# SSD mixer of a hybrid encoder on one core: silu as one ScalarE operation with its own table, in place of tanh and a VectorE operation

## The chip, the cores and the metric

The kernel runs on one core of a Trainium2 chip. Four compute engines of that core work side by side, each through its own list of instructions in order: TensorE (PE, matrix products), VectorE (DVE), ScalarE (ACT, which evaluates functions from a loaded table) and GpSimd (POOL). SyncE (SP) issues most transfers. The engines wait for each other by semaphores. The metric is the device time of one launch in microseconds, lower is better.

## The reference

The model is four layers over 256 tokens of width 1024: a Mamba-2 SSD mixer, a short convolution, a neighbourhood attention and a second SSD mixer, each followed by an MLP. The change touches the two SSD mixers alone:

```python
def ssd_mixer(x, w_in, conv_w, conv_b, dt_bias, a_log, d_skip, norm_w, w_out):
    zxbcdt = x @ w_in
    z = zxbcdt[..., :SSD_D_INNER]
    xbc = zxbcdt[..., SSD_D_INNER:SSD_D_INNER + SSD_CONV_DIM]
    dt_raw = zxbcdt[..., SSD_D_INNER + SSD_CONV_DIM:]
    xbc = jax.nn.silu(depthwise_conv(xbc, conv_w) + conv_b)
    xs, bm, cm = ...                       # the parts of xbc
    dt = jax.nn.softplus(dt_raw + dt_bias)
    y = ...                                # the scan in both directions over xs, dt, bm, cm:
                                           # decay = exp(cumsum of dt * a), states, products
    y = y.reshape(bsz, seq, SSD_D_INNER) * jax.nn.silu(z)
    return grouped_rmsnorm(y, norm_w) @ w_out
```

silu(v) is v * sigmoid(v), which equals v/2 * (1 + tanh(v/2)).

## The kernel before, in words

Weights stream from HBM in 226 units of 1 MB (units of 0.25 MB for dt), through three buffers. ACT rounds each unit to a high part (`w_high`, L1070) and DVE takes the rest (`w_low`, L1469); PE multiplies with both. The order of the work on each engine is written out by hand, and nothing reorders it.

An SSD mixer works through 8 groups g of 256 inner channels. For each group PE projects a unit z, a unit bc (B and C), a unit x, and multiplies an output unit so two groups behind. In the steady part (the loop over i = 2 to 6, four of whose passes, i = 3 to 6, are alike) one pass is, on PE: z(i); products of B and C of group i-1 (`state_products`, L836); transposes of x of group i-1 (`turn_xs`, L825); bc(i); `cross_chunk` (L847); `scan` (L860); x(i); so(i-2); transposes of the gated group i-1 (`turn_gated`, L871). `turn_xs(i-1)` and `turn_gated` share one PSUM bank, so the transposes of the next group wait until DVE has read the gated ones (`op_low`, written by `gated_low`, L1621).

The convolution of a unit is split: ACT copies the result into a padded tile (L1138) and makes the first tap (L1144), DVE adds four taps for two channel tiles (`taps`, L1601, eight operations). The taps were halved when they were read in, so the sum is v/2. Then ACT takes the tanh (`conv_tanh`, L1152) and DVE makes silu by (tanh + 1) * v/2 (`silu`, L1613). For z the same is done from PSUM (`z_tanh`, then `silu_z`); DVE halves that product later, when it gates (`gate_scan`, L1692).

The functions that ACT needs in a mixer are Exp (the decays, L1180, and two small ones), Ln (once), and Tanh, besides Copy, Identity, Square and Abs. Where a function isn't in the loaded table, the compiler puts an `ACT_TABLE_LOAD` into ACT's list just ahead of it.

On ACT a steady pass after the tanh of bc is: `squares(i-1)` (sums of squares of the gated group, L1209), half of the decays, `normalise(i-1)` (L1217, with a factor from POOL), the padded copy and first tap of x, the other decays, a `w_high`, the tanh of x, `gated_high(i-1)` (L1227), a `w_high`. On DVE it ends with `gated_low(i-1)`, and the next pass begins with two `w_low`.

Of the kernel before, what the change touches and what calls it, by code (L numbers as in the profile page):

```python
# [7 lines left out]
ALU = mybir.AluOpType  # L8
ACT = mybir.ActivationFunctionType
# [135 lines left out]
def build(nc, x, ln_mix_g, ln_mix_b, ln_ffn_g, ln_ffn_b, ffn_w_in, ffn_w_out, ssd_w_in, ssd_conv_w,  # L145
# [26 lines left out]
    with ExitStack() as ctx:  # L172
# [88 lines left out]
        tanh_done, silu_done = sem("tanh_done"), sem("silu_done")  # L261
# [790 lines left out]
        def _(act):  # L1052
# [39 lines left out]
            for s, (kind, j, names) in enumerate(subs):  # L1092
# [33 lines left out]
                elif kind == "ssd":  # L1126
# [104 lines left out]
                    def z_tanh(g):  # L1231
                        bank = finished(names[("z", g)])
                        tanh_of(bank[:, :], 0.5)

                    if s == 0:
                        split_to(2)
                        z_tanh(0)
# [19 lines left out]
                    if s:  # L1257
                        z_tanh(0)
                    z_tanh(1)
# [9 lines left out]
                    conv_tanh()  # L1269
                    start_conv("x", 0)  # L1270
                    shift_heads(0, early)
                    conv_tanh()
# [6 lines left out]
                    conv_tanh()  # L1279
# [4 lines left out]
                    conv_tanh()  # L1284
                    for i in range(2, G - 1):
                        z_tanh(i)
# [12 lines left out]
                        if i == 2:  # L1299
# [6 lines left out]
                            conv_tanh()  # L1306
                            decays(2, early)
                        else:
                            split_to(names[("bc", i)] + 4)
                            conv_tanh()  # L1310
# [6 lines left out]
                        conv_tanh()  # L1317
# [7 lines left out]
                    conv_tanh(1)  # L1325
                    split_to(names[("bc", G - 1)] + 4)
                    conv_tanh()
# [5 lines left out]
                    z_tanh(G - 1)  # L1333
# [103 lines left out]
        def _(dve):  # L1437
# [86 lines left out]
            for s, (kind, j, names) in enumerate(subs):  # L1524
# [34 lines left out]
                elif kind == "ssd":  # L1559
# [31 lines left out]
                    def taps(kind, g):  # L1591
# [15 lines left out]
                        return conv[:, c % 2, :, :].rearrange("p a b -> p (a b)")  # L1607
# [73 lines left out]
                    def gate_scan(g):  # L1681

                        m = n0 + g
                        if g:
# [10 lines left out]
                    def silu_z(g):  # L1695
                        m = n0 + g
                        bank = finished(names[("z", g)])
                        if m >= 3:
                            dve.wait_ge(gated, m - 2)

                        silu(tri_c[:, m % 3, :], bank[:, :])

                    def silu_bc(g, y):
                        m = n0 + g
                        if m >= 2:

                            dve.wait_ge(cb_ready, m - 1)
                        silu(tri_a[:, m % 2, :], y)

                    def silu_x(g, y):  # L1710
                        m = n0 + g
                        if m >= 2:
                            dve.wait_ge(xs_turned, m - 1)
                        silu(xsT[:, m % 2, :, :].rearrange("p a b -> p (a b)"), y)
# [32 lines left out]
                    if s:  # L1747
                        silu_z(0)
# [174 lines left out]
```

## Time and profile before

| | |
|---|---|
| time, three runs | 1509.84, 1510.29, 1513.03 us; median 1510.29 |
| the profiled execution | 1512.87 us, its span 1510.9 us |
| busy share of the span | PE 95%, PEld 88%, DVE 66%, ACT 51%, POOL 13% |
| chain that ended last, by engine | PE 20%, DVE 3%, ACT 1% |
| mean granted TensorE clock | 0.984 |
| first SSD mixer, second SSD mixer | from 0 to about 264 us, from about 1070 to about 1308 us |

The page gives the span in slices, the engines' busy shares, who waited for whom, and the instructions by line. A timeline row is: start, duration, engine, line, operation, output <- input, count, and in brackets the idle time of that engine just before, with what ended it. Two operations that follow each other on one engine overlap a little, so that durations add up to slightly more than the time between starts.

### The profile page before, as it was taken

Reading aid. Unit: us, or ns where it says so; the run is one execution under the profiler, and the core shown is the slowest. Engines: PE = TensorE matmul, PEld = TensorE weight load, DVE = VectorE, ACT = ScalarE, POOL = GpSimd, SP = SyncE. Lnnn points to the kernel's source line nnn. Section 1 sums busy time; section 2 is a strip of 40 time slices with the busy share of each in tenths; the row PEclk is TensorE's granted clock in tenths of the full one; section 3 lists DMA queues with packets and bytes.
Section 4 is the critical chain, followed back from the end, with each engine's and each line's share of the span. In section 5 each row is a group of like instructions: output and inputs, shape, how many; then the busy total and the mean of one; then the engine's idle time right before and its main releaser. Section 6 shows DMA issues by size and latency. Waiting matters only on the chain. (4 is left out here: it accounts for less than half of the span.)

```text
span 1510.9 us, 24629 instructions
## 1 busy us (share of the span) xinstructions
PE 1439.3 (95%) x9745; PEld 1330.4 (88%) x9745; DVE 1000.8 (66%) x1229; ACT 769.1 (51%) x1104; POOL 201.9 (13%) x245
## 2 busy tenths in 40 slices
PE   6899998999999999999999999999998999899996
PEld 6889997899989989999899889998988999799995
DVE  3899899654567585545744366456799898855545
ACT  2778685344434335443355525443487776454441
POOL 2123322432220000000000000000023222200000
PEclk9999999999999999999999999999999999999998
DMA  7566654466666465565553245645656563545550
GB/s 205 176 212 190 212 168 134 154 207 199 203 202 196 160 204 186 183 208 181 166 183 132 93 140 169 220 170 174 180 185 218 176 193 140 164 164 203 188 202 28
DMA packets 198192, 266.96 MB, mean 177 GB/s; under 512 B 11768, under 2 KB 167824, under 8 KB 198080
## 3 DMA queue, kind: packets, MB, share of 16 engines
q1 hardware_dynamic: 188720, 237.72, 47.9%
q0 software_dynamic: 9200, 27.55, 5.9%
q8 instruction: 78, 1.28, 0.4%
q14 instruction: 34, 0.28, 0.1%
q10 hardware_dynamic: 160, 0.13, 0.0%
HBM read 264.19 MB, written 1.18 MB: 176 GB/s over the span
## 5 line engine op out<-in xcount | busy, mean ns | idle before, releaser
L580 PE MATMUL acc<-xT,w_high 128*128 128x256 f32 x3264 | 598.0, 285 | 0.0
L1469 DVE TENSOR_TENSOR w_low<-raw,w_high 128x2048 fp32r<-128x2048 f32 (+1 forms) x226 | 512.2, 2276 | 92.3 <-ACT w_high L1070 64.2
L1070 ACT ACTIVATE w_high<-raw 128x2048 fp32r<-128x2048 f32 (+1 forms) x226 | 427.2, 1895 | 201.9 <-PE y L715 83.5
L580 PEld LDWEIGHTS acc<-xT,w_high 128*128 128x128 f32 x3264 | 514.2, 193 | 4.6 <-issue 1.0
L580 PE MATMUL acc<-xT,w_low 128*128 128x256 f32 x1632 | 463.2, 284 | 0.0
L715 PE MATMUL y<-w_high,opT 128*128 128x512 f32 x1408 | 397.9, 392 | 1.3 <-issue 1.0
L580 PEld LDWEIGHTS acc<-xT,w_low 128*128 128x128 f32 x1632 | 314.4, 193 | 0.0
L715 PEld LDWEIGHTS y<-w_high,opT 128*128 128x128 f32 x1408 | 260.0, 188 | 53.0 <-issue 2.7
L715 PE MATMUL y<-w_low,opT 128*128 128x512 f32 x704 | 223.0, 391 | 0.0
L1488 DVE TENSOR_TENSOR opT<-conv,opT 128x512 fp32r<-128x512 f32 x56 | 39.2, 701 | 264.6 <-issue 236.7
L601 PE MATMUL acc<-w_high,xT 128*128 128x256 f32 (+1 forms) x960 | 185.9, 295 | 9.9 <-DVE xT L1533 8.9
L601 PEld LDWEIGHTS acc<-w_high,xT 128*128 128x128 f32 x960 | 158.1, 202 | 13.5 <-issue 13.2
L715 PEld LDWEIGHTS y<-w_low,opT 128*128 128x128 f32 x704 | 132.5, 188 | 28.2
L601 PE MATMUL acc<-w_low,xT 128*128 128x256 f32 (+1 forms) x480 | 140.0, 292 | 0.0
L423 POOL TENSOR_TENSOR small<-small,minus_half 128x1 f32<-128x1 f32 x16 | 15.9, 992 | 834.4 <-DVE small L1509 834.4
L1113 ACT ACTIVATE conv<-acc 128x512 f32<-128x512 f32 x60 | 35.9, 598 | 148.4 <-PE acc L580 134.4
L1601 DVE SCALAR_TENSOR_TENSOR conv<-conv_pad,ssd_par,conv 128x256 f32<-128x256 f32 x256 | 107.4, 494 | 4.9 <-ACT conv L1144 4.9
L601 PEld LDWEIGHTS acc<-w_low,xT 128*128 128x128 f32 x480 | 97.0, 202 | 0.0
L1100 ACT ACTIVATE xT<-inner 128x512 fp32r<-128x512 f32 x32 | 18.6, 597 | 110.3 <-PE inner L681 109.7
L446 POOL TENSOR_TENSOR ring_a<-ring_b,decay_to_end 128x512 f32<-128x512 f32 x16 | 32.8, 2048 | 157.4 <-ACT ring_b L1200 153.2
L446 POOL TENSOR_TENSOR ring_b<-ring_b,own_token 128x512 f32<-128x512 f32 x16 | 44.4, 2776 | 23.8 <-DVE own_token L1652 23.8
L1152 ACT ACTIVATE tanh<-conv 128x512 f32<-128x512 f32 x32 | 20.1, 629 | 53.2 <-DVE conv L1601 53.2
(205 smaller groups left out, 1208.4 us busy)
## 6 DMA issues: line engine op xcount, KB each, us to landing
raw<-in_ffn_w_in SPq DMA_DIRECT2D x128, 512.0 KB, 4.6
raw<-in_ffn_w_out SPq DMA_DIRECT2D x128, 512.0 KB, 4.5
raw<-in_ssd_w_in SPq DMA_DIRECT2D x96, 512.0 KB, 5.4
E<-cumsum_dram POOLq DMA_DIRECT2D x32, 512.0 KB, 5.8
raw<-in_ssd_w_out SPq DMA_DIRECT2D x32, 512.0 KB, 4.4
raw<-in_sc_w_in SPq DMA_DIRECT2D x24, 512.0 KB, 4.6
raw<-in_na_w_qkv SPq DMA_DIRECT2D x24, 512.0 KB, 4.6
raw<-in_sc_w_out SPq DMA_DIRECT2D x8, 512.0 KB, 4.4
```

Of the source, the lines that this page charges most:

```text
L423: nc.gpsimd.tensor_tensor(small[:, 2 + t:3 + t], small[:, t:t + 1], half_neg[:, 0:1], ALU.pow).then_inc(rstd_done, 1)
L446: return nc.gpsimd.tensor_tensor(spread(dst, shape), spread(tri_b[:, n % 2, :], shape), factors, ALU.mult)
L580: mm = nc.tensor.matmul(bank[:, c * SEQ:(c + 1) * SEQ][:, span], w[:, col:col + P], xT[:, k, low, span], start=(k == 0 and part == 0), sto ...
L601: mm = nc.tensor.matmul(bank[:, t * width:(t + 1) * width], xT[:, k, low, t * P:(t + 1) * P], w[:, k * width:(k + 1) * width], start=(k == ...
L715: mm = nc.tensor.matmul(Y[t][c][:, :], opT[:, o % ACTS, low, k, t * P:(t + 1) * P], w[:, k * D + c * 512:k * D + (c + 1) * 512], start=(fi ...
L1070: nc.scalar.activation(w_high[:, u % SPLIT, c0:k * c], raw[:, u % RAW, c0:k * c], ACT.Copy).then_inc(w_high_done, 1)
L1100: nc.scalar.activation(xT[:, 4 * half:4 * half + 4, 0, t * P:(t + 1) * P], bank[:, :].rearrange("p (k c) -> p k c", k=4), ACT.Copy).then_i ...
L1113: nc.scalar.activation(conv[:, o % 2, :, :], views(bank[:, :]), ACT.Relu).then_inc(relu_done, 1)
L1152: nc.scalar.activation(th[:, m % 2, :], src, ACT.Tanh, scale=scale).then_inc(tanh_done, 1)
L1469: V.tensor_tensor(w_low[:, u % SPLIT, c0:k * c], raw[:, u % RAW, c0:k * c], f(w_high[:, u % SPLIT, c0:k * c]), ALU.subtract).then_inc(w_lo ...
L1488: V.tensor_tensor(low, src, high, ALU.subtract).then_inc(op_low, 1)
L1601: ins = V.scalar_tensor_tensor(out=y, in0=pad[:, c % 2, i, q:q + SEQ], scalar=tap(j, q, ct), in1=y, op0=ALU.mult, op1=ALU.add)
```

## The change

ACT gets one operation Silu in place of Tanh, and writes the result straight to where DVE's product went; the three DVE helpers `silu_z`, `silu_bc`, `silu_x` go, and their waits for a free destination move to ACT. Since silu of z is now whole, the gating product on DVE loses its factor 0.5. The tiles and the semaphore that PE waits for stay.

```diff
-                    def tanh_of(src, scale):
-                        m = n["th"]
-                        n["th"] += 1
+                    def conv_silu(back=0):
+
+                        c = n["conv"] - 1 - back
+                        m = c // 2
+                        act.wait_ge(taps_done, 2 * (c + 1))
+                        dst = xsT[:, m % 2, :, :].rearrange("p a b -> p (a b)") if c % 2 else tri_a[:, m % 2, :]
                         if m >= 2:
-                            act.wait_ge(silu_done, m - 1)
-                        nc.scalar.activation(th[:, m % 2, :], src, ACT.Tanh, scale=scale).then_inc(tanh_done, 1)
-
-                    def conv_tanh(back=0):
-                        c = n["conv"] - 1 - back
-                        act.wait_ge(taps_done, 2 * (c + 1))
-                        tanh_of(conv[:, c % 2, :, :].rearrange("p a b -> p (a b)"), 1.0)
+                            act.wait_ge(xs_turned if c % 2 else cb_ready, m - 1)
+                        nc.scalar.activation(dst, conv[:, c % 2, :, :].rearrange("p a b -> p (a b)"),
+                                             ACT.Silu, scale=2.0).then_inc(silu_done, 1)
...
-                    def z_tanh(g):
+                    def z_silu(g):
+                        m = n0 + g
                         bank = finished(names[("z", g)])
-                        tanh_of(bank[:, :], 0.5)
+                        if m >= 3:
+                            act.wait_ge(gated, m - 2)
+                        nc.scalar.activation(tri_c[:, m % 3, :], bank[:, :], ACT.Silu).then_inc(silu_done, 1)
...
-                    def silu(dst, half_y):
-                        m = n["th"]
-                        n["th"] += 1
-                        dve.wait_ge(tanh_done, m + 1)
-                        V.scalar_tensor_tensor(out=dst, in0=th[:, m % 2, :], scalar=1.0, in1=half_y,
-                                               op0=ALU.add, op1=ALU.mult).then_inc(silu_done, 1)
...
-                        V.scalar_tensor_tensor(out=gate[:, :], in0=gate[:, :], scalar=0.5, in1=tri_c[:, m % 3, :],
-                                               op0=ALU.mult, op1=ALU.mult).then_inc(gated, 1)
+                        dve.wait_ge(silu_done, silu_count("z", m))
+                        V.tensor_tensor(gate[:, :], gate[:, :], tri_c[:, m % 3, :], ALU.mult).then_inc(gated, 1)
```

ACT's list of before, in a steady pass of the loop from the tanh of bc (`conv`) to `gated_high` (`opT`), where `E` are the decays and `conv_pad` the padded copy:

```order
L1152 ACTIVATE tanh<-conv 128x512
L1209 ACTIVATE square,small<-gate 128x256 x2
L1180 ACTIVATE E<-E,neg_cumsum 128x128 x4
L1217 ACTIVATE gate<-gate,small 128x256 x2
L1138 ACTIVATE conv_pad<-acc 128x2x256
L1144 ACTIVATE conv<-conv_pad,ssd_par 128x256 x2
L1180 ACTIVATE E<-E,neg_cumsum 128x128 x4
L1070 ACTIVATE w_high<-raw 128x2048
L1152 ACTIVATE tanh<-conv 128x512
L1227 ACTIVATE opT<-inner,ssd_par 128x256 x2
```

The same stretch of ACT's list after the change (`ring_a` holds silu of B and C, `xsT` silu of x):

```order
L1155 ACTIVATE ring_a<-conv 128x512
L1208 ACTIVATE square,small<-gate 128x256 x2
L1179 ACT_TABLE_LOAD
L1179 ACTIVATE E<-E,neg_cumsum 128x128 x4
L1216 ACTIVATE gate<-gate,small 128x256 x2
L1138 ACTIVATE conv_pad<-acc 128x2x256
L1144 ACTIVATE conv<-conv_pad,ssd_par 128x256 x2
L1179 ACTIVATE E<-E,neg_cumsum 128x128 x4
L1070 ACTIVATE w_high<-raw 128x2048
L1155 ACT_TABLE_LOAD
L1155 ACTIVATE xsT<-conv 128x512
L1226 ACTIVATE opT<-inner,ssd_par 128x256 x2
```

A steady pass has two table loads: one between the squares and the first decays, one between `w_high` and silu of x. Silu of z and of bc find their table loaded. In the pass i = 2 there are three: that pass begins with Exp loaded, so one stands ahead of silu of bc and one right behind it. In the whole program there are 44 loads instead of 5.

DVE's list of before, from the gating product of one pass to the decayed products of the next:

```order
L1692 SCALAR_TENSOR_TENSOR gate<-gate,ring_c 128x512
L1613 SCALAR_TENSOR_TENSOR ring_a<-tanh,conv 128x512
L1469 TENSOR_TENSOR w_low<-raw,w_high 128x2048
L1601 SCALAR_TENSOR_TENSOR conv<-conv_pad,ssd_par,conv 128x256 x8
L1613 SCALAR_TENSOR_TENSOR xsT<-tanh,conv 128x512
L1621 SCALAR_TENSOR_TENSOR opT<-inner,ssd_par,opT 128x256 x2
L1469 TENSOR_TENSOR w_low<-raw,w_high 128x2048 x2
L1613 SCALAR_TENSOR_TENSOR ring_c<-tanh,acc 128x512
L1642 SCALAR_TENSOR_TENSOR E,small<-inner,ident 128x128 x2
```

The same stretch after the change:

```order
L1687 TENSOR_TENSOR gate<-gate,ring_c 128x512
L1471 TENSOR_TENSOR w_low<-raw,w_high 128x2048
L1603 SCALAR_TENSOR_TENSOR conv<-conv_pad,ssd_par,conv 128x256 x8
L1615 SCALAR_TENSOR_TENSOR opT<-inner,ssd_par,opT 128x256 x2
L1471 TENSOR_TENSOR w_low<-raw,w_high 128x2048 x2
L1636 SCALAR_TENSOR_TENSOR E,small<-inner,ident 128x128 x2
```

Three operations of 128x512 are gone from each pass and the rest stands in the same order. The lists of PE, POOL and SP are unchanged.

## Rows read from the trace of the kernel before

**Rows 1.** Windows: busy time of each engine, first mixer (heading, two stretches)
```profile
core 0: us, PE busy (x) PEld busy (x) DVE busy (x) ACT busy (x) POOL busy (x), PEclk, DMA share, GB/s
110.00:137.00 27.00, 23.39 (x170) 21.84 (x169) 24.39 (x38) 19.92 (x39) 8.13 (x6) 1.00 0.62 196
137.00:164.00 27.00, 27.00 (x201) 25.52 (x200) 24.53 (x37) 19.97 (x39) 8.11 (x6) 1.00 0.62 195
```

**Rows 2.** Waits of PE, whole span: us in total, times, longest
```profile
PE inner L825 <- DVE opT L1621: 7.2, 2, 3.6
PE inner L825 <- DVE xsT L1613: 5.5, 5, 1.4
```

**Rows 3.** Timeline of PE: first, second and fifth steady `turn_xs`, first mixer
```profile
115.36 0.63 PE L825 MATMUL inner<-ident,xsT 128*128 128x128 f32 x4 [3.61 <-DVE opT L1621]
...
142.61 0.63 PE L825 MATMUL inner<-ident,xsT 128*128 128x128 f32 x4
...
224.30 0.63 PE L825 MATMUL inner<-ident,xsT 128*128 128x128 f32 x4
```

**Rows 4.** Timeline of DVE: one steady pass, first mixer
```profile
141.59 0.88 DVE L1621 SCALAR_TENSOR_TENSOR opT<-inner,ssd_par,opT 128x256 fp32r<-128x256 f32 x2
...
146.78 0.68 DVE L1613 SCALAR_TENSOR_TENSOR ring_c<-tanh,acc 128x512 f32<-128x512 f32 x1
...
158.83 0.69 DVE L1692 SCALAR_TENSOR_TENSOR gate<-gate,ring_c 128x512 f32<-128x512 f32 x1
...
161.58 2.29 DVE L1469 TENSOR_TENSOR w_low<-raw,w_high 128x2048 fp32r<-128x2048 f32 x1 [1.46 <-POOL small L474]
164.14 3.26 DVE L1601 SCALAR_TENSOR_TENSOR conv<-conv_pad,ssd_par,conv 128x256 f32<-128x256 f32 x8 [0.27 <-ACT conv L1144]
168.17 0.69 DVE L1613 SCALAR_TENSOR_TENSOR xsT<-tanh,conv 128x512 f32<-128x512 f32 x1 [0.78 <-ACT tanh L1152]
168.82 0.88 DVE L1621 SCALAR_TENSOR_TENSOR opT<-inner,ssd_par,opT 128x256 fp32r<-128x256 f32 x2
```

**Rows 5.** Timeline of ACT: the same pass
```profile
158.23 0.63 ACT L1152 ACTIVATE tanh<-conv 128x512 f32<-128x512 f32 x1 [5.62 <-DVE conv L1601]
...
165.19 1.90 ACT L1070 ACTIVATE w_high<-raw 128x2048 fp32r<-128x2048 f32 x1
167.43 0.63 ACT L1152 ACTIVATE tanh<-conv 128x512 f32<-128x512 f32 x1 [0.35 <-DVE conv L1601]
167.97 0.82 ACT L1227 ACTIVATE opT<-inner,ssd_par 128x256 fp32r<-128x256 f32 x2
```

**Rows 6.** Timeline of ACT: a table load and its neighbours
```profile
44.84 1.89 ACT L1070 ACTIVATE w_high<-raw 128x2048 fp32r<-128x2048 f32 x1
46.75 1.28 ACT L1152 ACT_TABLE_LOAD   x1
48.05 0.60 ACT L1152 ACTIVATE tanh<-y 128x512 f32<-128x512 f32 x1
```

**Rows 7.** Timeline of ACT: the pass i = 2, first mixer
```profile
106.11 0.63 ACT L1152 ACTIVATE tanh<-conv 128x512 f32<-128x512 f32 x1 [1.68 <-DVE conv L1601]
...
110.61 1.89 ACT L1070 ACTIVATE w_high<-raw 128x2048 fp32r<-128x2048 f32 x1
112.95 0.63 ACT L1152 ACTIVATE tanh<-conv 128x512 f32<-128x512 f32 x1 [0.45 <-DVE conv L1601]
```

**Rows 8.** Timeline of PE: last group of the first mixer
```profile
238.46 0.66 PE L825 MATMUL inner<-ident,xsT 128*128 128x128 f32 x4 [1.38 <-DVE xsT L1613]
...
243.45 2.00 PE L860 MATMUL inner<-ring_b,E 128*128 128x64 f32 x16 [0.60 <-DVE E L1646]
```

**Rows 9.** Timeline of PE: fifth steady `turn_xs`, second mixer
```profile
1268.05 0.60 PE L825 MATMUL inner<-ident,xsT 128*128 128x128 f32 x4
```

**Rows 10.** Timeline of DVE: the `gated_low` ahead of it
```profile
1265.93 0.88 DVE L1621 SCALAR_TENSOR_TENSOR opT<-inner,ssd_par,opT 128x256 fp32r<-128x256 f32 x2
```

**Rows 11.** Windows: after a stall of PE (columns as in Rows 1)
```profile
45.00:52.00 7.00, 7.00 (x35) 7.00 (x36) 5.64 (x7) 4.02 (x5) 0.00 (x0) 0.52 0.58 173
...
116.00:122.00 6.00, 6.00 (x50) 5.96 (x50) 5.96 (x10) 5.69 (x14) 3.09 (x1) 1.00 0.56 153
...
1158.00:1162.00 4.00, 3.97 (x21) 4.00 (x22) 4.00 (x2) 4.00 (x7) 1.90 (x1) 0.57 0.11 18
```

More of the change, by code:

```diff
@@ L1257, in _ @@
                     if s:
-                        z_tanh(0)
-                    z_tanh(1)
+                        z_silu(0)
+                    z_silu(1)
                     act.wait_ge(ncs_done, mixer + 1)
@@ L1268, in _ @@
                     split_to(first + 7)
-                    conv_tanh()
+                    conv_silu()
                     start_conv("x", 0)
                     shift_heads(0, early)
-                    conv_tanh()
+                    conv_silu()
                     shift_heads(0, late).then_inc(e_shifted, 1)
@@ L1278, in _ @@
                     decays(0, late)
-                    conv_tanh()
+                    conv_silu()
                     start_conv("x", 1)
@@ L1283, in _ @@
                     split_to(first + 9)
-                    conv_tanh()
+                    conv_silu()
                     for i in range(2, G - 1):
-                        z_tanh(i)
+                        z_silu(i)
                         copy_cross(i - 1)
@@ L1305, in _ @@
                             normalise(1)
-                            conv_tanh()
+                            conv_silu()
                             decays(2, early)
@@ L1309, in _ @@
                             split_to(names[("bc", i)] + 4)
-                            conv_tanh()
+                            conv_silu()
                             squares(i - 1)
@@ L1316, in _ @@
                         split_to(names[("x", i)] + 4)
-                        conv_tanh()
+                        conv_silu()
                         gated_high(i - 1)
@@ L1324, in _ @@
                     start_conv("x", G - 1)
-                    conv_tanh(1)
+                    conv_silu(1)
                     split_to(names[("bc", G - 1)] + 4)
-                    conv_tanh()
+                    conv_silu()
                     copy_cross(G - 1)
@@ L1332, in _ @@
                     squares(G - 2)
-                    z_tanh(G - 1)
+                    z_silu(G - 1)
                     normalise(G - 2)
@@ L1691, in gate_scan @@
                         dve.wait_ge(y_added, m + 1)
-                        V.scalar_tensor_tensor(out=gate[:, :], in0=gate[:, :], scalar=0.5, in1=tri_c[:, m % 3, :],
-                                               op0=ALU.mult, op1=ALU.mult).then_inc(gated, 1)
[L1695 to L1714, printed above, removed]
+                        dve.wait_ge(silu_done, silu_count("z", m))
+                        V.tensor_tensor(gate[:, :], gate[:, :], tri_c[:, m % 3, :], ALU.mult).then_inc(gated, 1)
                     if s == 0:
                         split_to(2)
-                        silu_z(0)
                         split_to(3)
@@ L1746, in _ @@
                                     ALU.add).then_inc(ncs_done, 1)
-                    if s:
-                        silu_z(0)
-                    silu_z(1)
                     dve.wait_ge(cs_turned, mixer + 1)
                     V.tensor_copy(csT[:, :], inner_of[("cs_rows", j)][0:2 * HEADS, 0:SEQ]).then_inc(cs_rows, 1)
-                    y = taps("bc", 0)
+                    taps("bc", 0)
                     split_to(first + 6)
-                    silu_bc(0, y)
-                    y = taps("x", 0)
+                    taps("x", 0)
                     dve.wait_ge(ends_done, mixer + 1)
-                    silu_x(0, y)
                     join_decays(0)
-                    y = taps("bc", 1)
+                    taps("bc", 1)
                     decayed_products(0)
                     split_to(first + 7)
-                    silu_bc(1, y)
-                    y = taps("x", 1)
+                    taps("x", 1)
                     scale_cross(0)
                     split_to(first + 8)
-                    silu_x(1, y)
                     join_decays(1)
@@ L1780, in _ @@
                             join_decays(2)
-                            y = taps("bc", 2)
+                            taps("bc", 2)
                         else:
@@ L1785, in _ @@
                             add_cross(i - 1)
-                            y = taps("bc", i)
+                            taps("bc", i)
                             gate_scan(i - 1)
-                        silu_bc(i, y)
                         rms_known(i - 1)
                         split_to(names[("bc", i)] + 4)
-                        silu_x(i, taps("x", i))
+                        taps("x", i)
                         gated_low(i - 1)
@@ L1796, in _ @@
                     decayed_products(G - 2)
-                    y = taps("bc", G - 1)
+                    taps("bc", G - 1)
                     scale_cross(G - 2)
-                    silu_bc(G - 1, y)
-                    y = taps("x", G - 1)
+                    taps("x", G - 1)
                     add_own(G - 2)
-                    silu_x(G - 1, y)
                     join_decays(G - 1)
@@ L1806, in _ @@
                     split_to(names[("so", G - 4)] + 4)
-                    silu_z(G - 1)
                     add_cross(G - 1)
```

6 lines of the change are left out of this document (2 added, 4 removed).

## The prediction, made before the changed kernel ran

> **What bounds the kernel now.** I read the engines' shares first (PE 95% busy), then PE's waits, then the timelines of a steady pass. In a steady pass PE is busy for all of its 27 us, DVE for 24.5, ACT for 20 [rows 1]; by that view PE bounds the mixers and ACT has 7 us to spare. The timelines say something finer. The steady `turn_xs` of the first mixer start at 115.36, 142.61 and (the fifth) 224.30: four passes of 27.24 us [rows 3]. DVE's `gated_low`, which frees their bank, starts at 141.59 and at 168.82, 27.23 later [rows 4]. So the first mixer already runs at the pace of a ring that closes over DVE and ACT, with PE hardly behind: `gated_low` to the gating product on DVE, then squares, decays, normalise, first tap of x, `w_high`, tanh of x and `gated_high` on ACT, then `gated_low` again. PE's largest waits in the mixers hang on the same instruction: 3.6 us for `gated_low` in the pass i = 2 of each mixer [rows 2, 3].
>
> The ring has two parts. On DVE, from the end of `gated_low` (141.59 + 0.88 = 142.47) to the end of the gating product (158.83 + 0.69 = 159.52): 17.05 us. Then DVE waits for others (for POOL, for ACT's first tap, for the tanh) until it starts `gated_low` and ends it at 169.70 [rows 4]: 10.18 us. In this second part ACT works without a pause up to the end of `w_high` at 167.09, waits 0.35 for the taps, and takes tanh and `gated_high` [rows 5]. ACT's spare time, 5.62 us, lies elsewhere: ahead of the tanh of bc [rows 5].
>
> **The price of a load.** A `w_high` ends at 46.73, the load starts at 46.75 and takes 1.28, the tanh starts at 48.05 [rows 6]: 1.32 from the end of one operation to the start of the next. Without a load two operations overlap (167.43 + 0.63 is 168.06, the next starts at 167.97 [rows 5]), 0.09. So a load inside a run of work costs 1.41, and one that starts while ACT waits costs what is left of it. The bounds are 1.28, the row itself, and 1.41; I take 1.41, since the loads at issue stand between operations that are ready. The load is shown with Ln and with the table of Exp and Tanh only, Silu's own isn't in this trace; I take the same. Silu itself I take at the 0.63 of a tanh of the same size.
>
> The Trainium skill, "ScalarE: Activation LUTs" (What ACT_TABLE_LOAD costs), states 1283 ns for the load and another 1380 ns of drain, 2.66 us for every switch. By it each of the ten loads that I put on the path per mixer below would be 1.34 longer, about 27 us more in all. The trace has the 1.28 and no drain behind or ahead of it [rows 6], so I leave it out.
>
> **A steady pass, part by part.**
> - First load (Exp, behind the squares): ACT is in a run there, so all that follows moves by 1.41. `w_high` ends at 167.09 + 1.41 = 168.50. The first tap of x is late by as much; DVE already waits 0.27 for it, so its taps start at 164.14 + 1.41 and end at 168.8.
> - Second load (Silu, behind `w_high`): silu of x starts at 168.50 + 1.32 = 169.82, behind the taps, where the tanh started at 167.43. That is 2.39 later; the wait of 0.35 is eaten.
> - `gated_high` follows as it followed the tanh, and `gated_low` follows it: 2.39 later. DVE's silu of x fitted exactly beside `gated_high` (it ends at 168.86, `gated_high` at 168.79 [rows 4, 5]), so its removal gives nothing here.
> - Silu of bc leaves DVE just ahead of a wait of 1.46 for POOL [rows 4]; its removal lengthens that wait: nothing.
> - Silu of z leaves the DVE part of the ring, where no wait stands: 0.65 gained (0.68 busy less the overlap).
> - The new waits (ACT for a free `ring_a`, `xsT`, `ring_c`; DVE for silu of z) are for things done a pass earlier: nothing.
>
> Sum: 27.23 + 2.39 - 0.65 = 28.97 us, above the 27 that PE needs, so each pass is 1.74 longer and PE then idles nearly 2 us in each. Four passes per mixer lie between the first and fifth `turn_xs`: 7.0 us.
>
> **The pass i = 2.** Three loads. The first hides in the 1.68 us that ACT waits for the taps of bc. The second stands right behind silu of bc: `w_high` ends at 112.50 + 1.41 = 113.91. The third: silu of x starts at 115.23 instead of 112.95, so 2.28 later [rows 7], and PE's stall of 3.6 becomes about 5.9. What lies before this pass (two loads around the decays of groups 0 and 1 against six DVE operations less, and the waits of `turn_xs` for silu of x, at most 1.4 [rows 2]) I take at nothing, with 1 us either way per mixer.
>
> **The end of a mixer.** Silu of bc and of x leave the chain to the last `turn_xs`, whose wait of 1.38 goes; the load of Exp then stands between the copy of x and the last decays, for which `scan` already waits 0.60 [rows 8]: 1.41 back. Together nothing; bounds are 1.4 either way. The Silu load for the last z lies beside PE's output unit.
>
> **Elsewhere** the 39 added loads (44 less 5) are hidden: ahead of z(0) ACT waits for PE, in the attention it waits for DVE.
>
> **The sum.** First mixer 2.28 + 7.0 = 9.2. Second: the same on DVE, but there `gated_low` ended at 1266.81 and PE took `turn_xs` at 1268.05 [rows 9, 10], so 1.24 are absorbed: 8.0. Together 17.2; I take 17 on the profiled execution's 1512.87, thus 1529.9. That execution lies 2.6 above the median of the runs; on the median of 1510.29 it is **1527 us**, 1.1% slower.
>
> **The rivals.**
> - *Loads hide in ACT's waits.* ACT is idle for 26% of a pass. If the ring has slack that I don't see, only the two passes i = 2 pay: 1510.3 + 2 * 2.28 = 1515, less up to 1 for the relieved DVE, 1514. For it speaks [rows 1]; against it that the waits are not where the loads stand [rows 5].
> - *Faster: the loads run beside earlier work.* If a load were taken up while the operation ahead of it still runs, so that it costs at most 0.3, a pass of the ring falls to 27.23 - 0.65 + 0.6 - 0.35 = 26.8 or less, PE's 27 decide, and the removed DVE operations count: 1 us ahead of i = 2, 1.4 at the end of each mixer, 0.1 per pass. That is some 5 us less, 1505. The point from which it decides is 0.4 us per load. Against it: the load starts 0.02 behind the `w_high`'s end, not inside it [rows 6].
> - *A switch costs twice the row*, because operations in flight must end before it: 1.28 more for each of two loads in five passes of two mixers, 26 us, 1553. Against it: a gap of 0.02 on either side of the load [rows 6]. The drain of the Trainium skill, above, would act so.
> - *PE's clock falls.* The stall of 3.61 in the first mixer left the granted clock at 1.00, the one in the second gave 0.57 for 4 us, and in the window after another stall 0.52 for 7 us [rows 11]. With stalls of 5.9, 7 us at half cost 3.4 in each mixer, 1534 if nothing absorbs it. I expect PE's new idle time in the passes to absorb it.
>
> **Chances.** Forecast 78%, hidden loads 8%, faster 5%, doubled switch 4%, clock 5%. The range goes from the hidden loads (1514) to the clock case with the bounds of the start and end of the mixers (1534 + 3 = 1537). What a measurement of this kernel can tell from no change is 0.2%, 3 us: slower 90%, same 5% (part of the hidden case), faster 5%.
>
> **What would show it.** After: 44 loads of 1.28 us, 20 or more directly between two operations; `turn_xs` of the steady passes 29 us apart and each waiting for DVE's `gated_low`; PE stalled nearly 6 us in the pass i = 2; DVE idle for some 4 us in all between the gating product's `w_low` and `gated_low`; the time outside the mixers unchanged. The forecast is wrong if passes stay near 27.2 us (the ring has slack), if a load has idle time of ACT beside it that nobody releases, or if PE's time per matmul rises in the passes.

## The result, and the profile after

| | before | after |
|---|---|---|
| median of the compared runs | 1511.66 us (four runs, 1509.84 to 1514.88) | 1528.28 us (four runs, 1527.97 to 1529.18) |
| ratio, 95% interval | | 1.0106 (1.0090 to 1.0122) |
| the profiled execution, its span | 1512.87, 1510.9 us | 1528.07, 1526.1 us |
| mean granted TensorE clock | 0.984 | 0.978 |

The forecast was 1527 (1514 to 1537), slower. Compared again with five runs of after and nine of before, the ratio was 1.0105 (1.0090 to 1.0120).

**PE's transposes.** Timeline of PE after, the first mixer: the `turn_xs` of the pass i = 2 and of the first, second and fourth steady pass that follow (start, duration, engine, line, what; in brackets the idle time ahead and who ended it). They answer to [rows 3].

```profile
114.25 1.09 PE L825 MATMUL inner<-ident,xsT 128*128 128x128 f32 x4 [5.89 <-DVE opT L1615]
...
143.46 0.60 PE L825 MATMUL inner<-ident,xsT 128*128 128x128 f32 x4
...
172.17 0.63 PE L825 MATMUL inner<-ident,xsT 128*128 128x128 f32 x4 [0.99 <-DVE opT L1615]
...
230.14 0.63 PE L825 MATMUL inner<-ident,xsT 128*128 128x128 f32 x4 [0.99 <-DVE opT L1615]
```

From the first to the last of them 115.89 us pass, where it was 108.94. The stall of the pass i = 2 grew from 3.61 to 5.89, and from 172.17 on PE waits in every pass for DVE's `gated_low`.

**The ring.** Timelines of ACT and DVE after in the pass of [rows 4, 5]; the gating product (L1687, before L1692) stands at 158.82, before at 158.83, so the two can be read side by side without an offset. First ACT:

```profile
158.22 0.63 ACT L1155 ACTIVATE ring_a<-conv 128x512 f32<-128x512 f32 x1 [4.84 <-DVE conv L1603]
...
160.27 0.19 ACT L1208 ACTIVATION_READ_ACCUMULATOR square<-gate 128x1 f32 x1
160.47 1.28 ACT L1179 ACT_TABLE_LOAD   x1
161.77 1.28 ACT L1179 ACTIVATE E<-E,neg_cumsum 128x128 f32<-128x128 f32 x4
...
166.54 1.90 ACT L1070 ACTIVATE w_high<-raw 128x2048 fp32r<-128x2048 f32 x1
168.46 1.28 ACT L1155 ACT_TABLE_LOAD   x1
169.75 0.63 ACT L1155 ACTIVATE xsT<-conv 128x512 f32<-128x512 f32 x1
170.29 0.82 ACT L1226 ACTIVATE opT<-inner,ssd_par 128x256 fp32r<-128x256 f32 x2
```

Then DVE:

```profile
142.14 0.88 DVE L1615 SCALAR_TENSOR_TENSOR opT<-inner,ssd_par,opT 128x256 fp32r<-128x256 f32 x2 [2.39 <-ACT opT L1226]
...
158.82 0.69 DVE L1687 TENSOR_TENSOR gate<-gate,ring_c 128x512 f32<-128x512 f32 x1
161.57 2.29 DVE L1471 TENSOR_TENSOR w_low<-raw,w_high 128x2048 fp32r<-128x2048 f32 x1 [2.06 <-POOL small L474]
165.50 3.26 DVE L1603 SCALAR_TENSOR_TENSOR conv<-conv_pad,ssd_par,conv 128x256 f32<-128x256 f32 x8 [1.63 <-ACT conv L1144]
171.15 0.88 DVE L1615 SCALAR_TENSOR_TENSOR opT<-inner,ssd_par,opT 128x256 fp32r<-128x256 f32 x2 [2.39 <-ACT opT L1226]
```

`w_high` starts at 166.54 instead of 165.19, silu of x at 169.75 where the tanh started at 167.43, `gated_low` at 171.15 instead of 168.82: 2.33 later. Both loads lie in ACT's run of work, with a gap of 0.01 to 0.02 on either side; all that is saved is the wait of 0.35 for the taps [rows 5], which the second takes up. In the same pass ACT idles for 4.84 us ahead of silu of bc, where no load stands. DVE's waits from the product to `gated_low` are 2.06 + 1.63 + 2.39, 6.08 us in a pass; the two behind `w_low` make 4.02, where some 4 were forecast.

**PE's share.** Windows of one pass after, answering to [rows 1] (busy time of each engine, granted clock, DMA):

```profile
core 0: us, PE busy (x) PEld busy (x) DVE busy (x) ACT busy (x) POOL busy (x), PEclk, DMA share, GB/s
167.00:196.00 29.00, 27.53 (x202) 25.70 (x201) 22.82 (x35) 22.90 (x42) 8.15 (x6) 1.00 0.57 181
```

PE was busy for all of 27 us; now it idles for 1.5 of 29 (nearly 2 were forecast), with a granted clock of 1.00, and DVE does 22.82 us of work instead of 24.5.

**The pass i = 2.** Timeline of ACT after, answering to [rows 7]:

```profile
102.71 0.63 ACT L1155 ACTIVATE ring_a<-conv 128x512 f32<-128x512 f32 x1 [0.39 <-DVE conv L1603]
103.36 1.28 ACT L1179 ACT_TABLE_LOAD   x1
...
110.54 1.28 ACT L1155 ACT_TABLE_LOAD   x1
111.83 0.63 ACT L1155 ACTIVATE xsT<-conv 128x512 f32<-128x512 f32 x1
```

From silu of bc to silu of x 9.12 us pass, where 6.84 lay between the two tanhs: 2.28 more.

**The end of the mixer.** Timeline of PE after, last `turn_xs` and last `scan` of the first mixer, answering to [rows 8]:

```profile
242.74 0.60 PE L825 MATMUL inner<-ident,xsT 128*128 128x128 f32 x4
...
249.05 2.00 PE L860 MATMUL inner<-ring_b,E 128*128 128x64 f32 x16 [1.96 <-DVE E L1640]
```

The wait of 1.38 is gone and the wait of 0.60 has become 1.96. The `scan` comes 18.91 us behind the fifth `turn_xs`, where it was 19.15.

### The profile page after: what moved, and what is told of

It reads as the page before. It is cut to its first block and busy times, and to the rows that moved or that the text cites. A ratio compares the mean times of both kernels' runs of the same rounds, so it can differ in the third digit from the quotient of the medians.

```text
span 1526.1 us, 24588 instructions
## 1 busy us (share of the span) xinstructions
PE 1446.5 (95%) x9745; PEld 1334.8 (87%) x9745; DVE 971.8 (64%) x1181; ACT 819.0 (54%) x1143; POOL 203.9 (13%) x245
## 3 DMA queue, kind: packets, MB, share of 16 engines
q8 instruction: 78, 1.28, 0.3%
## 5 line engine op out<-in xcount | busy, mean ns | idle before, releaser
L715 PEld LDWEIGHTS y<-w_high,opT 128*128 128x128 f32 x1408 | 263.1, 191 | 52.7 <-issue 1.4
L601 PE MATMUL acc<-w_high,xT 128*128 128x256 f32 (+1 forms) x960 | 181.8, 291 | 9.5 <-DVE xT L1535 8.7
L601 PEld LDWEIGHTS acc<-w_high,xT 128*128 128x128 f32 x960 | 154.5, 198 | 13.2 <-issue 12.9
L1603 DVE SCALAR_TENSOR_TENSOR conv<-conv_pad,ssd_par,conv 128x256 f32<-128x256 f32 x256 | 108.9, 498 | 24.5 <-ACT conv L1144 24.5
L1100 ACT ACTIVATE xT<-inner 128x512 fp32r<-128x512 f32 x32 | 18.7, 597 | 109.5 <-PE inner L681 108.9
L519 POOL DMA_DIRECT2D E<-in_na_rpb x64 | 34.2, 540 | 92.2 <-ACT conv L1113 91.1
```

The source lines that it names most:

```text
L519: pool.dma_start(dst, src).then_inc(window_landed[h % WINDOW_BUFS], 16)
L601: mm = nc.tensor.matmul(bank[:, t * width:(t + 1) * width], xT[:, k, low, t * P:(t + 1) * P], w[:, k * width:(k + 1) * width], start=(k == ...
L715: mm = nc.tensor.matmul(Y[t][c][:, :], opT[:, o % ACTS, low, k, t * P:(t + 1) * P], w[:, k * D + c * 512:k * D + (c + 1) * 512], start=(fi ...
L1100: nc.scalar.activation(xT[:, 4 * half:4 * half + 4, 0, t * P:(t + 1) * P], bank[:, :].rearrange("p (k c) -> p k c", k=4), ACT.Copy).then_i ...
L1603: ins = V.scalar_tensor_tensor(out=y, in0=pad[:, c % 2, i, q:q + SEQ], scalar=tap(j, q, ct), in1=y, op0=ALU.mult, op1=ALU.add)
```

## The experiments

Where a run is cut into stretches below, "front" is from a mixer's first `turn_xs` to that of the pass i = 2, "passes" the four steady passes after it, "rest" all else in the span. The first number is of the first mixer, the second of the second.

| kernel | median us | ratio to before (95%) | front | passes | rest |
|---|---|---|---|---|---|
| before, as profiled first | 1511.66 | | 50.40, 50.38 | 108.94, 110.02 | 1191.2 |
| e5, before again | 1510.80 | 1.0002 (0.9992 to 1.0012) | 50.39, 50.36 | 110.87, 109.99 | 1183.7 |
| after, as profiled first | 1528.28 | 1.0106 (1.0090 to 1.0122) | 53.45, 52.33 | 115.89, 115.87 | 1188.6 |
| e12, after again | 1527.52 | 1.0105 (1.0090 to 1.0120) | 53.34, 53.28 | 115.85, 115.84 | 1187.1 |
| e1, Silu, steady decays grouped | 1515.64 | 1.0034 (1.0019 to 1.0050) | 53.41, 53.22 | 110.55, 110.44 | 1186.9 |
| e2, before + loads on the ring | 1529.81 | 1.0131 (1.0116 to 1.0146) | 50.40, 50.34 | 120.76, 120.69 | 1183.8 |
| e3, before + loads in a wait | 1507.84 | 0.9978 (0.9968 to 0.9988) | 50.39, 50.54 | 108.90, 110.01 | 1186.4 |
| e4, Silu for z alone | 1512.83 | 1.0020 (1.0012 to 1.0029) | 50.51, 50.45 | 112.05, 112.04 | 1187.8 |
| e6, Silu, three places grouped | 1505.52 | 0.9968 (0.9958 to 0.9978) | 50.26, 51.76 | 110.01, 108.50 | 1184.5 |
| e7, Silu, end alone | 1526.48 | 1.0107 (1.0089 to 1.0124) | 52.30, 52.30 | 115.86, 115.83 | 1187.1 |
| e8, tanh, three places grouped | 1514.32 | 1.0025 (1.0013 to 1.0038) | 50.67, 50.45 | 108.87, 108.89 | 1194.7 |
| e9, Silu, two places | 1509.72 | 0.9992 (0.9979 to 1.0005) | 52.76, 51.48 | 108.51, 108.51 | 1185.8 |
| e10, tanh, two places | 1510.02 | 0.9992 (0.9983 to 1.0002) | 50.48, 50.46 | 108.90, 108.85 | 1191.6 |
| e11, z alone, decays grouped | 1508.04 | 0.9981 (0.9972 to 0.9990) | 50.49, 50.45 | 108.52, 111.02 | 1184.2 |

The passes are the sharp measure: for the same list of work they repeat to 0.1 us where the ring sets the pace. The rest moves by several us between traces of one kernel (e5 against the first trace of before), so a median alone can't tell 2 or 3 us of one edit from that. Some 3 us of the rest, ahead of the first `turn_xs`, go with the kernel (see e5 and e12).

**e1. The same loads, off the ring.**

```diff
                             split_to(names[("bc", i)] + 4)
+                            decays(i, early)
+                            decays(i, late)
                             conv_silu()
                             squares(i - 1)
-                            decays(i, early)
                             normalise(i - 1)
                         start_conv("x", i)
-                        decays(i, late)
+                        if i == 2:
+                            decays(i, late)
```

> The changed kernel with one edit: in the passes i > 2 both halves of the decays stand together ahead of silu of bc, so that the load for Exp and the load for Silu fall into ACT's wait for the taps of bc, and none is left between the gating product and gated_high. The number of loads is the same. Theory (a load costs what it adds to the ring of DVE and ACT): a pass falls from 28.95 us to the 27.0 that PE needs, since 2.4 us of loads leave the ring and the 0.65 of the z stays saved; four passes in each of two mixers, 8 x 1.95 = 15.6 less 1 that the second mixer's passes don't give back, so 1528.3 - 14.6 = 1513.7 (1511 to 1516); steady turn_xs 27.0 to 27.3 apart. The stall in the pass i = 2 (5.9) and the lost clock at the end of each mixer stay. Rival (the switch costs wherever it stands, or Silu and its waits cost): 1528, passes stay at 28.9.

ACT of e1 ahead of silu of bc:

```profile
151.94 1.28 ACT L1179 ACT_TABLE_LOAD   x1
153.24 2.46 ACT L1179 ACTIVATE E<-E,neg_cumsum 128x128 f32<-128x128 f32 x8
155.71 1.28 ACT L1155 ACT_TABLE_LOAD   x1
157.01 0.63 ACT L1155 ACTIVATE ring_a<-conv 128x512 f32<-128x512 f32 x1
```

And two steady `turn_xs` of e1, which no longer wait:

```profile
169.12 0.60 PE L825 MATMUL inner<-ident,xsT 128*128 128x128 f32 x4
...
196.25 0.60 PE L825 MATMUL inner<-ident,xsT 128*128 128x128 f32 x4
```

As many loads, Silu everywhere, and a pass is 27.1 us instead of 29: neither the number of switches nor Silu costs a pass anything, but where they stand. Only the first pass, behind the stall of 5.89, still took 29.2. The median is 1515.64, with 1513.7 expected: 12.6 of the 16.6 us are gone. e1 moves the decays too (2.4 us less on ACT's part of the ring), so it doesn't price the loads alone; e2 and e3 do.

**e2 and e3. Two loads added to the kernel before, on the ring and in a wait.** In e2 behind the squares, in e3 ahead of the tanh of bc:

```diff
+                    def other_table():
+                        nc.scalar.activation(spare[:, 0:1], tap(j, 0, 0), ACT.Silu)
+                        nc.scalar.activation(spare[:, 1:2], tap(j, 0, 0), ACT.Exp)
...
                             squares(i - 1)
+                            other_table()
                             decays(i, early)
```

> The kernel before with one addition: in the passes i > 2, between the squares and the first half of the decays, ACT computes a Silu and an Exp of one column into a spare tile, so that two loads of 1.28 us stand there, on the ring. Theory (loads on the ring are paid in full): 2 x 1.28 and two operations of one column of about 0.2 each by the smallest ACT rows (0.19), 2.9 in all; a pass 27.23 + 2.9 = 30.1, eight passes 23.2, less 1.24 of slack in the second mixer: 1511.7 + 22 = 1533.7 (1530 to 1537). Rival (ACT is idle for a fourth of a pass and absorbs them): 1512.

> The same addition to the kernel before as in the run e2, but ahead of the tanh of bc, where ACT waits 5.6 us for DVE's taps in each pass. Theory: the same two loads and the same two small operations cost nothing there, 1511.7 (1509 to 1515), and steady turn_xs stay 27.2 apart. Rival (a load disturbs ACT or its neighbours wherever it stands): up to 22 us, as in e2.

ACT of e2 behind the squares:

```profile
158.80 0.19 ACT L1214 ACTIVATION_READ_ACCUMULATOR square<-gate 128x1 f32 x1
159.01 1.28 ACT L1185 ACT_TABLE_LOAD   x1
160.30 0.20 ACT L1185 ACTIVATE spare<-ssd_par 128x1 f32<-128x1 f32 x1
160.51 1.28 ACT L1186 ACT_TABLE_LOAD   x1
161.80 0.20 ACT L1186 ACTIVATE spare<-ssd_par 128x1 f32<-128x1 f32 x1
```

PE of e2, two steady passes:

```profile
141.13 0.63 PE L826 MATMUL inner<-ident,xsT 128*128 128x128 f32 x4
...
171.32 0.63 PE L826 MATMUL inner<-ident,xsT 128*128 128x128 f32 x4
```

ACT of e3 ahead of the tanh of bc:

```profile
148.48 1.28 ACT L1185 ACT_TABLE_LOAD   x1
...
149.98 1.28 ACT L1186 ACT_TABLE_LOAD   x1
151.28 0.20 ACT L1186 ACTIVATE spare<-ssd_par 128x1 f32<-128x1 f32 x1
154.12 0.63 ACT L1153 ACTIVATE tanh<-conv 128x512 f32<-128x512 f32 x1 [2.64 <-DVE conv L1607]
```

On the ring a pass is 30.19 instead of 27.24: 2.95 for two loads and two small operations, with 2.9 expected. In the wait the same four instructions cost the passes nothing (108.90 and 110.01 against 108.94 and 110.02); the wait of 5.6 is 2.64 long. e2's median is 4 below what I expected and just under its range, all of it in the rest. e3 came out 0.22% under the kernel before, also under its range, though its passes are the same; that too lies in the rest (most of it ahead of the first `turn_xs`, see e5 and e12), and sets how little such a difference says.

**e4. Silu for z alone**, the tanh of bc and x and their products left as they were. Its core on ACT:

```diff
-                        tanh_of(bank[:, :], 0.5)
+                        if m >= 3:
+                            act.wait_ge(gated, m - 2)
+                        nc.scalar.activation(tri_c[:, m % 3, :], bank[:, :], ACT.Silu).then_inc(z_done, 1)
```

> The kernel before with Silu for z alone; bc and x keep the tanh on ACT and the multiplication on DVE. By the order of ACT's instructions the table of Silu serves tanh of bc too, so that of a steady pass's two loads one (for Silu, ahead of z) stands outside the ring and one (for Exp, behind the squares) on it, and the pass i = 2 has none between normalise and gated_high. Theory (place decides): a pass is 27.23 + 1.41 - 0.65 = 28.0, 0.76 longer, eight passes 6.1, less 1.24 in the second mixer: 1511.7 + 4.9 = 1516.6 (1513 to 1519); the stall of the pass i = 2 stays near 3.6. Rival 1 (each load costs alike, by number: 26 loads of the 44): about half of the change, 1520. Rival 2 (relief of DVE decides): 1507.

ACT of e4 in one steady pass: the load ahead of silu of z, the tanh of bc without one, the load ahead of the decays:

```profile
196.06 1.28 ACT L1231 ACT_TABLE_LOAD   x1
...
210.35 0.63 ACT L1147 ACTIVATE tanh<-conv 128x512 f32<-128x512 f32 x1 [4.10 <-DVE conv L1599]
...
212.61 1.28 ACT L1175 ACT_TABLE_LOAD   x1
```

Two steady `turn_xs` of e4:

```profile
195.30 0.63 PE L820 MATMUL inner<-ident,xsT 128*128 128x128 f32 x4
...
223.33 0.63 PE L820 MATMUL inner<-ident,xsT 128*128 128x128 f32 x4
```

28.03, with 28.0 expected: one load on the ring (1.41) less the 0.65 of the z. This is the one run that sees both terms of the sum alone. The stall of the pass i = 2 stayed at 3.60, as said. The median is 3.8 under the expected one and just under its range; against e3, whose first `turn_xs` comes at the same time (60.9 and 60.8), it is 5.0 more, with 4.9 expected, but that choice of reference was made afterwards.

**e11. e4 with the decays grouped as in e1**, so that Exp's load goes into the wait too.

> e4 (Silu for z alone) with the decays grouped ahead of tanh of bc in the passes i > 2, so that the load of Exp moves off the ring into ACT's wait of 4.1 and the load of Silu stays ahead of z. Theory: steady turn_xs 27.1 to 27.2 apart instead of 28.0, 5 us less than e4's 1512.8: 1508 (1505 to 1511). Rival (e4's slower passes come from the load ahead of z, which delays shift, w_high and so DVE): 1513.

1508.04, and passes of 27.1 in the first mixer. In the second the first pass took 29.66, with the granted clock at 0.50 and 0.75 behind the stall of 3.59, the others 27.1. The load ahead of z costs nothing.

**e5 and e12. Both kernels once more.**

> The kernel before once more, unchanged, for a second trace of it: its first turn_xs came at 64.96 us of the span, that of the changed kernel and of four experiments at 59.4 to 60.9, because PE waited 4.45 us for the first split weights of z(1) where the others waited 1.3. Theory A (the start is a draw of when the weights land): now near 60 or near 65, and a time within 1507 to 1515. Theory B (the start belongs to this kernel's build): 65 again, with every later anchor as in the first trace.

> The changed kernel once more, unchanged, for a second trace of it. By the first pair of traces the change cost 3.05 and 1.95 us up to the second pass of each mixer, 6.95 and 5.85 in four passes, 0.2 to 2.3 at the end of each mixer, and what the first turn_xs and the stretch between the mixers differed by (-4.2 and -0.9) was put down to draws. Theory A (the ring is exact, the ends and the start are draws of landing times and of the clock): the four passes 115.9 and 115.9 again, up to the pass i = 2 52.3 or 53.4, the first turn_xs anywhere in 59 to 65, the span after the fifth steady turn_xs of the second mixer 241.5 to 245.1; 1526 to 1530. Theory B (start and ends belong to the changed program): 60.8 and 245.1 again, within 0.5.

The first `turn_xs` of before came at 62.51 this time, against 64.96: neither near 60 nor at 65, so neither theory of e5 holds as it stands. In e12 the start (60.73 against 60.80) is as theory B has it, the end (244.1 us behind the fifth steady `turn_xs` of the second mixer, against 245.1) as theory A.

Over all fourteen traces the start is not a mere draw. In the four of kernels without any Silu (before, e5, e8, e10) the first `turn_xs` came at 62.5 to 65.0, in the ten others at 59.1 to 60.9. That holds for e2 and e3 too, where the added instructions come only after it. From 8 to 12 us of the span the DMA engines moved 111 to 191 GB/s in the four and 256 to 281 in the ten, and the weights of z(1) came later. Timelines of ACT, where it waits for them, in before and then in e3:

```profile
18.15 1.91 ACT L1070 ACTIVATE w_high<-raw 128x2048 fp32r<-128x2048 f32 x1 [3.89 <-DMA raw<-in_ssd_w_in]
...
15.03 1.91 ACT L1071 ACTIVATE w_high<-raw 128x2048 fp32r<-128x2048 f32 x1 [2.58 <-DMA raw<-in_ssd_w_in]
```

No run shows why. But some 3 us in every comparison of a kernel that has a Silu with one that has none lie here, and not in what the edit does to the mixers: e2, e3 and e4 came out 3.8 to 3.9 below what was expected of them, of which 0.9 is the kernel before itself (1510.8 beside them, 1511.7 in the expectations).

Before's passes differ by what the granted clock (a share of full speed) did behind the stall of 3.6. Here e5, where the same stall left it at 0.50 for the next 4 us:

```profile
112.90 1.09 PE L825 MATMUL inner<-ident,xsT 128*128 128x128 f32 x4 [3.61 <-DVE opT L1621]
```

```profile
114.00:118.00 4.00, 4.00 (x20) 4.00 (x20) 3.96 (x6) 4.00 (x9) 3.03 (x1) 0.50 0.43 114
```

In the first trace of before the same stall at the same place was followed by 1.00 [rows 11]. The first steady pass took 27.25 there and 29.51 here.

**e6 to e10. Regrouping elsewhere, with Silu and with tanh.** e6 adds two edits to e1, e7 has the second of them alone, e8 is e6 with tanh, e9 and e10 are e6 and e8 without the second edit:

```diff
                             squares(1)
                             split_to(names[("bc", 2)] + 4)
+                            decays(2, early)
+                            decays(2, late)
                             normalise(1)
                             conv_silu()
-                            decays(2, early)
...
                     conv_silu()
+                    decays(G - 1, early)
+                    decays(G - 1, late)
                     copy_cross(G - 1)
                     copy_xs(G - 1)
-                    decays(G - 1, early)
-                    decays(G - 1, late)
```

> e1 with the two other places mended as well: in the pass i = 2 both halves of the decays of group 2 stand ahead of normalise and silu of bc (one load between the copies and the second turn_xs instead of three), and at the end of the mixer the last decays stand ahead of the two copies of the last group. Theory: silu of x in the pass i = 2 starts at about 109.4 of the after trace's time instead of 111.83, so PE's stall there falls from 5.9 to 3.0 to 3.6, the first steady pass no longer pays for a slow clock (27.2 instead of 29.1), and the last scan starts 1.5 earlier with its wait back at about 0.5 and the clock at 1.00. From e1's 1515.6: 2 x (2.6 + 1.0) + 2 = 9 less, 1507 (1503 to 1511). Rival (the reordered work only moves the wait): 1514 to 1516.

> The changed kernel with the end of the mixer alone mended: the last decays stand ahead of the copies of E and x of the last group, so that the load for Exp runs while ACT waits for the joined decays and the decays start 1.5 earlier. Theory (the load lengthens scan's wait from 0.60 to 1.96 and the clock falls behind that wait): scan(7) waits 0.5, its 16 matmuls take 2.0 us instead of 3.67 in the second mixer, the granted clock behind it is 1.00, and the span after the fifth steady turn_xs of the second mixer falls from 245.1 to 242.9 or less, what follows the first mixer by 0 to 2: 1528.3 - 3 = 1525.3 (1523 to 1527). Rival (the clock falls for another reason, or the time is lost again at PE's next wait): 1528, with the low clock still there or moved behind the next wait.

> The kernel before (tanh and DVE's multiplications) with the same three reorderings of the decays as e6. Theory: without loads there is little to hide; in a steady pass normalise waits for POOL's result anyway and the taps of x follow it, so that gated_low gains 0 to 0.35 and PE's 27.1 decides; in the pass i = 2 DVE's own chain (silu of bc, w_low, taps of x) ends where it did, and the stall stays at 3.6: 1510 (1507 to 1511), 0 to 1.5 less at the end of each mixer. If it comes out as fast as e6, Silu gives nothing once its loads are hidden. Rival (the reordering is what helps, with or without Silu): 1504.

> e6 without its third edit: Silu with the decays grouped in the steady passes and in the pass i = 2, the end of the mixer as in the changed kernel (copies first, scan waits 1.96 for the last decays). Theory (the first two edits carry e6; the third only exchanges scan's wait of 1.96 for cross_chunk's wait of 1.75 to 2.04 for POOL): turn_xs as in e6 (32.4, then 27.1 apart), 1505.5 plus 0 to 3, 1507 (1504 to 1510). Rival (the third edit is worth what e7 showed, 1.8, or more): 1508 to 1512.

> e8 without its third edit: tanh, decays grouped in the two places, the end of the mixer as in the kernel before. Theory (e8 lost at the end of each mixer, where cross_chunk waited 2.1 for POOL and the clock stood at 0.58 behind it for 8 us, against 1.00 there in the kernel before; its passes were as short as any, 108.9 in four): 1514.3 - 2 x 2.5 = 1509 (1507 to 1511), the same as the kernel before. Rival (grouped decays cost something in the passes): 1514.

e6 came in at 1505.52 (1507 expected): the stall of the pass i = 2 fell to 1.96 and 0.63 and all passes but one are 27.1. It is 0.32% under the kernel before, the fastest here; but e3, which moves nothing in the passes, is 0.22% under it, so that hardly more than 0.1% is the edit's. Fronts and passes of e6 add up to 320.5 us, where the two traces of before have 319.7 and 321.6. e10 is the same as before, so the decays' order alone gives nothing. Silu with the loads of its steady passes hidden (e9) gives next to nothing: four passes are 0.3 to 0.4 shorter than in e10, since PE's 27.1 us decide them, but the fronts are 2.3 and 1.0 longer, and the medians of the two are equal with a start that came 5.6 us earlier in e9's trace.

The second edit (the third in the expectations, which count e1's) did not do what I expected. It took `scan`'s wait away and set another just ahead of it. PE of e7, second mixer:

```profile
1300.03 1.10 PE L847 MATMUL inner<-ring_a,E 128*128 128x256 f32 x4 [2.04 <-POOL ring_a L446]
```

The copy of x now stands behind the decays, and POOL's product for `cross_chunk` waits for it. With Silu that is 2.04 in place of 1.96, with tanh 2.1 in place of 0.60; so e8 lost 4.3 us against e10, while e6 gained 4.2 on e9. e7 is 1.8 under the changed kernel, but by the ratios to before (1.0107, and 1.0105 and 1.0106) it gained nothing. The loss agrees with the waits, e6's gain only in its sign at best, and how it splits I leave open. My expectation for e8 was wrong for want of that wait. It also had the stall of the pass i = 2 at 3.6, where 1.8 was measured; `turn_xs` came no earlier for it (32.2 us behind the one ahead of it, as in the kernel before).

## Why the prediction was right, and where its sum was not

**The ring: right, term by term.** A pass that grows from 27.23 to 28.97 was forecast; `gated_low` stands 29.01 apart, `turn_xs` 28.98. The load and its lost overlap are 161.77 - 160.27 = 1.50 from the last read of the squares to the decays, where it was 0.09: 1.41. Silu of x comes 2.32 later (2.39 forecast). The DVE part fell from 17.05 to 159.51 - 143.02 = 16.49, 0.56 instead of 0.65. Two small misses cancel. Four passes: 6.95 against 7.0. e4 confirms one load and the z, e2 two loads, e3 and e1 the place.

**The price of a switch: right.** All 44 loads take 1.28. A rival had a second 1.28 for each; in e2 the operations behind two successive loads start 0.01 after them, and a pass would have been 2.6 longer. That also answers the drain that the Trainium skill, "ScalarE: Activation LUTs" (What ACT_TABLE_LOAD costs), adds to the load: none is seen on either side of any load shown here.

**The pass i = 2: right.** 2.28 later, a stall of 5.9 forecast and 5.89 measured. Ahead of it I took nothing, within 1; the fronts are 1.95 to 3.05 longer where 2.28 stands for the pass, so -0.3 to +0.8.

**The second mixer: right sum, wrong reason.** I took 1.24 of slack between `gated_low` and `turn_xs` as absorbed there [rows 9, 10]. The passes are 5.85 longer, 5.76 forecast. But the slack isn't the mixer's: it is what before lost to the low clock behind its stall of 3.60, and e5 shows the same loss, larger, in the first mixer. The ring of before keeps 27.23 in the second mixer too; PE, once behind, needs 27.12 for a pass and so makes up only 0.11 in each:

```profile
1184.23 0.88 DVE L1621 SCALAR_TENSOR_TENSOR opT<-inner,ssd_par,opT 128x256 fp32r<-128x256 f32 x2
1211.46 0.88 DVE L1621 SCALAR_TENSOR_TENSOR opT<-inner,ssd_par,opT 128x256 fp32r<-128x256 f32 x2
```

After, PE has 1.5 us to spare in a pass, the ring paces it, and four passes repeat to 0.05; before carries that draw, 108.9 to 110.9. So the step should have stood as a range of 0 to 2 for each mixer.

**The clock: judged rightly.** Behind the stall of 5.89 the clock was low, and the first steady pass of after took 29.21 instead of 28.97. Windows of PE alone:

```profile
114.00:118.00 4.00, 3.75 (x18) 0.50 0.07 12
118.00:122.00 4.00, 4.00 (x32) 0.89 1.12 306
```

Four passes are still 115.89: PE's idle time takes it up, as expected.

**The end of a mixer: larger than forecast, the cause open.** Up to the last `scan` the two terms cancel as forecast (0.24 in favour of after). I stopped there. Behind `scan`'s longer wait PE ran slow, in the second mixer:

```profile
1299.88 3.67 PE L860 MATMUL inner<-ring_b,E 128*128 128x64 f32 x16 [1.96 <-DVE E L1640]
```

```profile
1300.00:1304.00 4.00, 4.00 (x18) 0.50 0.07 17
```

In e12 the `scan` behind the same wait took 2.00, and the clock came down a little later. From the fifth steady `turn_xs` of the second mixer to the end: 242.85 and 242.77 before, 245.14 and 244.1 after, so 1.3 to 2.3 where I had 0, bounds 1.4. In the first mixer the clock of before falls to 0.50 as well (from 271 to 273 us), and the two are equal: from the fifth `turn_xs` to the next stage's first product into the bank y (277.37 and 283.38) 53.1 and 53.2 us pass. That the longer wait causes the low clock isn't shown. e7 has a wait of 2.04 in each mixer; in the second the clock behind it stayed at 1.00, in the first it fell to 0.50 and `scan` took 3.52:

```profile
246.97 1.22 PE L847 MATMUL inner<-ring_a,E 128*128 128x256 f32 x4 [2.04 <-POOL ring_a L446]
247.98 3.52 PE L860 MATMUL inner<-ring_b,E 128*128 128x64 f32 x16
```

Nor is the difference surely the change's: the same stretch took 243.1 in e1, whose mixer ends as that of after, and 244.45 in e4, whose mixer ends as that of before with a wait of 0.60.

**The total: right, in part by luck.** With two traces each, fronts and passes of both mixers are 320.7 before and 337.9 after: 17.2, and the forecast had 17. The medians differ by 16.6 and 16.3. Between the two stand terms that the forecast had at nothing and that partly cancel: a start 3.0 us earlier on average (in the first pair PE waited 1.31 for the split weights of z(1) instead of 4.45), a last end 1.8 longer, and the stretch between the mixers, which differs by 5 us between the two traces of before alone. Without that stretch 17.2 + 1.8 - 3.0 leaves 16.0. The first pair of traces alone would have misled: its spans differ by 15.2, made up of 17.8 in those stretches and 2.3 at the last end, less a start that was 4.2 earlier and 0.7 between the mixers.

**The rivals.** Hidden loads: true where ACT waits, as e1 and e3 show, not of the two on the ring. Of the 39 added loads 16 stand in the steady passes and 6 in the passes i = 2, so that 17 and not 39 lie elsewhere. They leave no mark between the mixers: from the fifth steady `turn_xs` of the first to the first `turn_xs` of the second 882.6 and 882.2 us pass after, 883.4 and 878.4 before. Faster: a load is not taken up while the operation ahead of it runs, it starts 0.02 behind. DVE was relieved of 1.8 us of work in a pass (24.63 to 22.80 in windows cut at `turn_xs`), and only the part that stood on the ring, the z, shortened a pass.

## What to carry to other kernels

Price an operation by the wait beside it: the same two loads cost 2.95 us a pass between operations that were ready, and nothing 8 us earlier, where the engine waited. Before a function moves to another table, write down the order of functions on that engine and group each table's work inside its longest wait; where that can't be done, keep to the table that is loaded. Split a small difference by stretches in two traces of each kernel: here the work repeats to 0.1 us where a chain sets the pace, while start, clock and ends move by several. And compare such a stretch over all kernels before it is called a draw: the start was not one.

## What was not expected of the hardware

Tanh is served by Silu's table as well as by Exp's: in e4 the tanh of bc follows silu of z with no load between them, and the load comes only ahead of the decays. A switch back and forth can therefore be spared on one side. And the length of a stall does not say what the clock does behind it: 3.61 left it at 1.00 in one execution and at 0.50 in another of the same kernel, so did 1.96 (`scan` of the second mixer, e12 and after), and 2.04 did both in one execution of e7.
